# Two transformer blocks in fp32 on one core: high and low operand parts joined into one product in three projections

## What was changed

The high and low parts of the activation operand lie side by side for each contraction step, so that `up`, `uv` and `fup` multiply the weights' high part by both in one product of 512 columns; the product with the weights' low part stays at 256 columns and is added to the second half. These groups are split in two of 256 output features, each with four contraction steps per weight tile. PSUM then holds two partial results per feature: VectorE scales each, and adds them (three operations of 512 columns per half group, where one of 1024 per group was). The buffers that receive them are doubled (`craws`, `frls`). The scaling of `x` between the blocks is issued a piece per weight tile, ahead of other work, once its factor is known.

```diff
+    def paired(name, w, col):
+        group(("half",) + name, w, 0, col, 256, 16, kc=4)
+        group(name, w, 0, col + 256, 256, 16, kc=4)
...
-            group(("up", g), "w_up", 0, 512 * g, 512, 16)
-            group(("uv", g), "w_up", 0, FF1 + 512 * g, 512, 16)
+            paired(("up", g), "w_up", 512 * g)
+            paired(("uv", g), "w_up", FF1 + 512 * g)
...
-            group(("fup", g), "w_ffn_up_2", 0, 512 * g, 512, 16)
+            paired(("fup", g), "w_ffn_up_2", 512 * g)
...
-        hh = sb("hh", [128, 16, T], FR)
-        hl = sb("hl", [128, 16, T], FR)
-        gh = sb("gh", [128, 16, T], FR)
-        gl = sb("gl", [128, 16, T], FR)
+        hs = sb("hs", [128, 16, 2, T], FR)
+        gs = sb("gs", [128, 16, 2, T], FR)
+        hh, hl, gh, gl = hs[:, :, 0, :], hs[:, :, 1, :], gs[:, :, 0, :], gs[:, :, 1, :]
...
-        ug, uv, cth, craw = al(1024, 4), al(1024, 4), al(1024, 4), al(1024, 4)
+        ug, uv, cth = al(1024, 4), al(1024, 4), al(1024, 4)
+        craws = {"up": al(1024, 4), "uv": al(1024, 4)}
+        pair1 = al(512, 2)
...
-        frl = al(1024, 4)
+        frls = [al(1024, 4), al(1024, 4)]
+        pair2 = al(512, 2)
...
+                            elif n == 256:
+                                both = (hs if kind_of(name) in ("up", "uv") else gs)[:, o + k, :, :].rearrange("p w t -> p (w t)")
+                                for f in range(2):
+                                    to, c = psum(name)[:, 512 * f:512 * f + 512], slice(128 * f, 128 * f + 128)
+                                    pe.mm(to, sh[:, q, c], both, first, False)
+                                    mm = pe.mm(to[:, 256:512], sl[:, q, c], ah, False, last)
...
             def relu(g):
-                yield
-                a.wait_ge(*evicted(("fup", g)))
+                frl = frls[g % 2]
+                yield
+                a.wait_ge(dve_step, ("scaled", ("fup", g)))
...
+            def evict_pair(name, buf, other):
+                dst = buf[:, 0:2, :] if name[0] == "half" else buf[:, 2:4, :]
+                ps = psum(name).rearrange("p (f w t) -> p f w t", f=2, w=2)
+                v.wait_ge(tile_done, end[name])
+                v.tt(dst, ps[:, :, 1, :], bc(rb, 2), ALU.mult).then_inc(dve_step)
+                v.tt(other, ps[:, :, 0, :], bc(rb, 2), ALU.mult).then_inc(dve_step, ("evict", name))
+                v.tt(dst, dst, other, ALU.add).then_inc(dve_step, ("scaled", name))
...
-                evict_scaled(name, craw)
+                evict_pair(name, craw, pair1)
...
             def relu(g):
-                if g:
-                    v.wait_ge(act_step, ("fh", g - 1))
-                evict_scaled(("fup", g), frl)
+                frl = frls[g % 2]
+                evict_pair(("fup", g), frl, pair2)
...
-                    lanes[2] += [drive("lora"), drive("scale")]
+                    lanes[2] += [scale_when_known(), drive("lora")]
...
+                elif kind == "half":
+                    first.insert(0, thread)
...
+            def scale_when_known():
+                yield [(dve_step, ("rb", 2))]
+                first.append(drive("scale"))
...
             for g in range(12):
                 if g < 11:
+                    group(("half", "up", g))
                     group(("up", g))
+                    group(("half", "uv", g))
                     group(("uv", g))
...
                 if g < 16:
+                    group(("half", "fup", g))
                     group(("fup", g))
```

More of the change, by code:

```diff
@@ L454, in build @@
         at = nc.sbuf_base
-        hh = sb("hh", [128, 16, T], FR)
-        hl = sb("hl", [128, 16, T], FR)
-        gh = sb("gh", [128, 16, T], FR)
-        gl = sb("gl", [128, 16, T], FR)
-        assert nc.sbuf_base == at + 4 * 4 * 16 * T
-        hf, lf, gf = [nc.alloc_sbuf_tensor_at(name, [128, n], F, offset=at + 4 * o)
-                      for name, n, o in (("hf", 4096, 0), ("lf", 4096, 4096), ("gf", 8192, 8192))]
+        hs = sb("hs", [128, 16, 2, T], FR)
+        gs = sb("gs", [128, 16, 2, T], FR)
+        hh, hl, gh, gl = hs[:, :, 0, :], hs[:, :, 1, :], gs[:, :, 0, :], gs[:, :, 1, :]
+        assert nc.sbuf_base == at + 2 * 4 * 32 * T
+        hf, gf = [nc.alloc_sbuf_tensor_at(name, [128, 32 * T], F, offset=at + 4 * o) for name, o in (("hf", 0), ("gf", 32 * T))]
         AR = 21804
@@ L510, in build @@
         ends = [top[:, 0:1024], top[:, 1024:2048], top[:, 2048:3072], top[:, 2048:3072]]
-        upper = [gf[:, 2048:3072], gf[:, 3072:4096], gf[:, 6144:7168], gf[:, 7168:8192]]
+        upper = [gf[:, o:o + 1024] for o in (4096, 5120, 6144, 7168)]
         norms = [Norm("in", "ln1", (gh, gl), ends), Norm("ln2", "ln2", (hh, hl), ends),
@@ L530, in build, with kind_of @@
                    "pool": 2, "fup": 3, "pg": 4}
+        def kind_of(name):
+            return name[1] if name[0] == "half" else name[0]
         def operand(name):
+            if name[0] == "half":
+                return operand(name[1:])
             kind = name[0]
@@ L566, in build @@
         mt0 = wbase + 1280
-        hl_f, hh_f = lf[:, 0:2048], hf[:, 0:2048]
+        hl_f, hh_f = hf[:, 2048:4096], hf[:, 0:2048]
         mtmp = Area(ar[:, mt0:AR])
@@ L589, in build @@
             gset.append(b)
-        ga = [four(b[:, o:o + 1024]) for b in (hf, lf) for o in (2048, 3072)]
+        ga = [four(hf[:, o:o + 1024]) for o in (4096, 5120, 6144, 7168)]
         al = Area(ar[:, :])
-        ug, uv, cth, craw = al(1024, 4), al(1024, 4), al(1024, 4), al(1024, 4)
+        ug, uv, cth = al(1024, 4), al(1024, 4), al(1024, 4)
+        craws = {"up": al(1024, 4), "uv": al(1024, 4)}
+        pair1 = al(512, 2)
         wfa = W("ln1")
@@ L629, in build @@
         al = Area(ar[:, rbase + 6404:AR])
-        psets.append(pair_set(Area(gf[:, 2048:4096], gf[:, 6144:8192]), al))
+        psets.append(pair_set(Area(gf[:, 4096:6144], gf[:, 6144:8192]), al))
         kr = [al(256), gf[:, 6656:6912]]
@@ L633, in build @@
         assert rest.shape[1] >= 1024
-        psets.append(pair_set(Area(hf[:, 0:2048], lf[:, 1536:2048]), Area(lf[:, 0:1536], gf[:, 6912:8192], rest)))
+        psets.append(pair_set(Area(hf[:, 0:2048], hf[:, 3584:4096]), Area(hf[:, 2048:3584], gf[:, 6912:8192], rest)))
         home, former = {}, {}
         al = Area(ar[:, :])
-        frl = al(1024, 4)
+        frls = [al(1024, 4), al(1024, 4)]
+        pair2 = al(512, 2)
         al = Area(ar[:, :])
@@ L681, in weights @@
                                     mm = pe.mm(to, al[:, c], sh[:, q, :], False, last)
+                            elif n == 256:
[4 more added lines that the diff above has]
+                                    mm = pe.mm(to[:, 256:512], sl[:, q, c], ah, False, last)
+                                    if q < kc - 1 or f == 0:
+                                        yield
                             else:
@@ L902, in pool @@
                 pe.wait_ge(loaded[f"pw{wi}"], 0)
-                b, pd = banks.take(pe, ("pool", wi)), two(gf[:, 512 * wi:512 * wi + 512])
+                b, pd = banks.take(pe, ("pool", wi)), two(gf[:, 1024 * wi:1024 * wi + 512])
                 mms([(b[:, 256 * f:256 * f + 256], pw[wi % 2][:, k, 128 * f:128 * f + 128], pd[:, k, :], f == 0 and k == 0,
@@ L1332, in conv_up @@
                 g, val = name[1], name[0] == "uv"
-                dst, base = (uv, n44 + 4 * g) if val else (ug, 4 * g)
+                dst, base, craw = (uv if val else ug), (n44 if val else 0) + 4 * g, craws[name[0]]
                 yield
-                a.wait_ge(*evicted(name))
+                a.wait_ge(dve_step, ("scaled", name))
                 if g:
@@ L1660, in evict_scaled, with evict_half @@
                 v.tt(dst, four(psum(name)), bc(rb, 4), ALU.mult).then_inc(dve_step, ("evict", name))
+            def evict_pair(name, buf, other):
[5 more added lines that the diff above has]
+                v.tt(dst, dst, other, ALU.add).then_inc(dve_step, ("scaled", name))
+            def evict_half(name, buf):
+                evict_pair(name, buf, pair2 if name[1] == "fup" else pair1)
+                yield
             def evict_qk(g):
@@ L1978, in pool @@
                 u, w = pool_u[wi // 2][:, f0:f0 + 2, :], 2 << wi
-                pd = two(gf[:, 512 * wi:512 * wi + 512])
+                pd = two(gf[:, 1024 * wi:1024 * wi + 512])
                 yield
@@ L2144, in vector_program @@
             progs |= {("epi", ("fup", g)): relu(g) for g in range(16)} | {("epi", ("pg", g)): gate(g) for g in range(3)}
+            progs |= {("epi", ("half", n, g)): evict_half(("half", n, g), craws[n]) for n in ("up", "uv") for g in range(11)}
+            progs |= {("epi", ("half", "fup", g)): evict_half(("half", "fup", g), frls[g % 2]) for g in range(16)}
             return progs
@@ L2454, in epilogue @@
                     until((dve_step, "rbn"))
-                elif kind in norm_of and kind != "lora":
-                    while not known((dve_step, ("rb", norm_of[kind]))):
```

(2 more changed lines are left out.)

## The computation

```python
# block 1
h = rms_norm(x, ln2)
u = causal_dwconv(h @ w_up, ffn_conv, ffn_conv_bias)     # 2048 -> 2 x 5632
u_gate, u_val = jnp.split(u, 2, axis=-1)
x = x + (jax.nn.silu(u_gate) * u_val) @ w_down
x = rms_norm(x, final_norm)
# block 2 ... (pool and RWKV-7 mixing) ...
h2 = rms_norm_2(x, mlp_norm)
x = x + jnp.square(jax.nn.relu(h2 @ w_ffn_up)) @ w_ffn_down   # 2048 -> 8192 -> 2048
```

## Baseline

| | before |
|---|---|
| time, median of 3 runs | 3005.17 us (3000.43 to 3006.7) |
| profiled execution: time, span | 2999.01 us, 2997.2 us |
| TensorE busy / VectorE busy / ScalarE busy | 97% / 63% / 49% |
| chain that ended last: TensorE, VectorE, ScalarE | 84%, 7%, 4% |
| mean granted TensorE clock | 0.985 |

### Profiler output for the unedited kernel

The page is one execution under the profiler, slowest core; times in us unless marked ns, Lnnn a source line. Parts: engine busy times, 40 slices in busy tenths (PEclk is TensorE's granted clock), DMA queues, the critical chain, the costliest instruction groups (busy, mean ns, idle before and its releaser), DMA issues.

```text
span 2997.2 us, 54743 instructions
## 1 busy us (share of the span) xinstructions
PE 2914.5 (97%) x23504; PEld 2848.6 (95%) x23504; DVE 1891.2 (63%) x2130; ACT 1464.3 (49%) x1891; POOL 175.4 (6%) x143
## 2 busy tenths in 40 slices
PE   8999999999999999999999999999899999999998
PEld 8988899999999999999998998898899999999997
DVE  6467765456566666666667667557655555655565
ACT  5356555444454444444446556554544444444454
POOL 1010110000000000000001012021000000000000
PEclk9999999999999999999999999989999999999999
DMA  6534423555555555555555532313465666566654
GB/s 216 186 117 153 157 90 104 183 184 174 191 176 190 183 177 189 184 183 177 182 186 158 170 92 85 113 50 97 133 183 183 184 183 183 183 181 185 183 175 134
DMA packets 134979, 482.19 MB, mean 161 GB/s; under 512 B 14896, under 2 KB 18352, under 8 KB 134608
## 3 DMA queue, kind: packets, MB, share of 16 engines
q1 hardware_dynamic: 134736, 478.68, 50.5%
HBM read 476.53 MB, written 2.10 MB: 160 GB/s over the span
## 4 chain that ended last, share of the span: by engine, by line
PE 84%; DVE 7%; ACT 4%; issue 3%; DMA 1%; POOL 0%; DVEq 0%; SPq 0%; ACTq 0%; POOLq 0%
PE psm L187 76%; PE psb L187 7%; ACT ar L203 2%; DVE ar L225 2%; DVE ar L215 1%; DVE slo L215 1%; DMA raw<-in_w_in 1%; PE psb L190 1%; ACT shi L203 1%; DVE x L215 1%; DVE gl L225 0%; ACT L203 0%; DVE ar L229 0%; ACT hh L203 0%; ACT gf L203 0%
## 5 line engine op out<-in xcount | busy, mean ns | idle before, releaser
L215 DVE TENSOR_TENSOR slo<-raw,shi 128x1024 fp32r<-128x1024 f32 (+1 forms) x901 | 1128.5, 1258 | 711.6 <-ACT shi L203 710.5
L203 ACT ACTIVATE shi<-raw 128x1024 fp32r<-128x1024 f32 (+1 forms) x901 | 947.6, 1054 | 1157.7 <-PE psm L187 980.7
L187 PE MATMUL psm<-gh,shi 128*128 128x256 f32 x3664 | 1051.8, 287 | 18.9 <-DVE slo L215 15.3
L187 PE MATMUL psm<-gl,shi 128*128 128x256 f32 x3664 | 1040.7, 284 | 0.0
L187 PE MATMUL psm<-gh,slo 128*128 128x256 f32 x3664 | 1040.6, 284 | 0.0
L187 PE MATMUL psm<-hh,shi 128*128 128x256 f32 x3408 | 977.5, 287 | 18.2 <-DVE slo L215 9.7
L187 PE MATMUL psm<-hl,shi 128*128 128x256 f32 x3408 | 967.8, 284 | 0.0
L187 PE MATMUL psm<-hh,slo 128*128 128x256 f32 x3408 | 967.7, 284 | 0.0
L187 PEld LDWEIGHTS psm<-gh,shi 128*128 128x128 f32 x3664 | 706.5, 193 | 26.7 <-DVE slo L215 16.5
L187 PEld LDWEIGHTS psm<-gl,shi 128*128 128x128 f32 x3664 | 706.3, 193 | 1.0 <-issue 0.3
L187 PEld LDWEIGHTS psm<-gh,slo 128*128 128x128 f32 x3664 | 705.7, 193 | 0.3
(11 more groups left out here) (199 smaller groups left out, 1322.2 us busy)
## 6 DMA issues: line engine op xcount, KB each, us to landing
raw<-in_w_in SPq DMA_DIRECT2D x240, 512.0 KB, 3.7
raw<-in_w_up SPq DMA_DIRECT2D x176, 512.0 KB, 4.0
raw<-in_w_ffn_up SPq DMA_DIRECT2D x128, 512.0 KB, 4.1
raw<-in_w_ffn_down SPq DMA_DIRECT2D x128, 512.0 KB, 3.6
raw<-in_w_down SPq DMA_DIRECT2D x88, 512.0 KB, 3.8
raw<-in_w_out SPq DMA_DIRECT2D x64, 512.0 KB, 3.7
raw<-in_w_ple_gate SPq DMA_DIRECT2D x32, 512.0 KB, 3.9
raw<-in_w_branch_b SPq DMA_DIRECT2D x16, 512.0 KB, 3.5
```

What stands on the lines that cost most here:

```text
L187: return self.issued(self.eng and self.eng.matmul(out, lhs, rhs, start=start, stop=stop, skip_group_check=True), cost)
L203: return self.issued(self.eng and self.eng.activation(out, in_, fn, scale=scale, **kw), cost)
L215: return self.issued(self.eng and self.eng.tensor_tensor(out, a, b, op), self.cost(out))
```

## A guess before measuring

The prediction took TensorE to bound the kernel wherever the change acts, and summed 3005.2 - 35.0 (joined products) + 2 (evictions) - 3 (spread scaling) = 2969.2 us; it predicted 2969 us, between 2957 and 2986.

## On the chip

The kernel needs nearly the same time, 0.37% less.

The changed kernel takes 2991.91 us (median of 9 runs, 2985.66 to 2996.93), the kernel before 3002.2 us beside it (9 runs, 2998.94 to 3006.7): a ratio of 0.9963, 95% interval 0.9953 to 0.9973. It is faster by some 10 us, where 36 us were forecast.

What follows compares the result with a forecast made beforehand.

Steps and rivals of the forecast that it cites:

- TensorE bounds the kernel wherever the change acts: Gated and squared-ReLU feed-forward: TensorE busy for all 60 us at clock 1.00, two thirds of it in the touched operations' products.
- A joined pair therefore costs 224.6 instead of 239.0 ns, 14.4 ns less: In up, uv and fup, two 256-column products become one of 512; 2,432 joined pairs save 35.0 us.
- VectorE pays up to 3.3 us more for the eviction of a group, it fits, and 2 us are charged: 38 groups' evictions add up to 125 us on VectorE; idle time and four weight buffers absorb it, 2 us charged.
- The forecast's 2.9 us per 60 us for one group in 46: VectorE's added work per 60 us with one group in 46 us, set against 21 and 25 us idle.
- The scaling of `x` between the blocks, spread over the weight tiles, gives 3 us back: Where TensorE waits 9.3 us for split weights and is busy 21.81 of 25 us, spread scaling returns 3 us.
- The way to slower, 3045 us by low halves of the weights coming late after every half group: Eviction triplets delay low halves; TensorE waits some 1 us after each of 76 half groups, 3045 us; chance of slower 0.04.

## Looking back

### Why the gain was a third of the forecast

Main cause: multiplying the weights' high part by both operand parts in one product of 512 columns, instead of two of 256, saved 6.6 ns each time, where 14.4 were forecast. Three 256-column products took 360.0 ns, the 512-column one and the 256-column one behind it (a pair, below) 353.4 ns. 2,432 pairs x 6.6 ns are 16 us instead of 35. With the joined product alone taken back and all else kept, the kernel took 3002.8 us, 1.0008 of the kernel before (0.9997 to 1.0019): without the joining no gain is left.

Of the 16 us the kernel's time shows 10 (3002.2 to 2991.9 us). In the profiled executions two places behind the halved groups lost 9.9 us (4.95 and 4.9), and two others gained 3.5 us each. So the mis-sized pair explains 19 of the 26 us that were missing; the rest is the price of the halved groups, charged at 2 us, less what those two places gained, and part of it is not resolved by the runs.

- **"TensorE bounds the kernel wherever the change acts": right.** In the steady stretches it is busy for 44 of 44 us before and after, at a granted clock of 1.00 (2.4 GHz). The three operations have two thirds of the time in the gated feed-forward (two of three 23.04-us groups) but only half in the second block's (one of two), which changes no term of the sum.
- **"A joined pair therefore costs 224.6 instead of 239.0 ns, 14.4 ns less" (two products with the weights' high part made one), 35.0 us in all: the step that failed.** It took the rates of products in streams of one size and supposed that they add when sizes alternate. By their starts, 256-column products come every 120.0 ns and 512-column products every 226.7 ns, so 13.3 ns was there to be had. The other 1.1 ns a pair (2.7 us) came from dividing a stretch by its count, which includes products that lie only partly in it. The alternation of one wide and one narrow product took 353.4 ns rather than 346.7, which lost 6.7 ns a pair, 16.3 us. 35.0 less 2.7 less 16.3 is the 16 us that the groups' lengths show (23.04 us before, 22.61 after). The kernel before had shown a sign of it: its first 512-column products behind 256-column ones start 233, 236, 228, 233 and 230 ns apart, before the rate settles at 227. That it is the mixing is shown by exclusion. With the narrow product sent to another place in PSUM a pair still took 353.3 ns. With both products wide they came every 226.7 ns in the same place of the kernel. With all of them narrow, operand parts and PSUM halves changing just as often, they came every 120.0 ns. And with the same products in another order the pair got cheaper: 348.4 ns in twos, 349.2 ns in eights, where the kernel took 2981.77 us, 0.9933 of the kernel before (0.9916 to 0.9950). What in TensorE makes it so stays open; a weight load stands before every product in all of these kernels, so the load and the product aren't separated either.
- **VectorE pays up to 3.3 us more for the eviction of a group, it fits, and 2 us are charged: right in the steady stretches, too small elsewhere.** An eviction became six operations of 0.69 us where one of 1.22 us was, 2.9 us more a group, and TensorE lost nothing to it there. (The forecast's 2.9 us per 60 us for one group in 46 should have been 4.3 by its own 3.3 us; it would have fitted as well.) Two places did lose.
  - The first up group of the second block, behind a norm. It took 28.13 us before and was evicted at its end; halved, its first eviction comes after 16 us and needs the norm by then, while the norm's input comes some 18 us into the group in both kernels. It took 32.58 us, and TensorE waited 2.1 us for that input, where the kernel before did not wait for it. The five experiments that keep the half groups and the amount of work (the product with the low part narrow) show the same wait, 2.3 to 7.1 us, and took 31.0 to 37.0 us. With the joined product alone taken back it is there too (3.7 us of 34.2), so the joining is not its cause. The clock has the other share: a mean of 0.89 over 32.5 us, where it was 1.00, is an estimated 3.6 us of full-speed time; in all, the group waited 4.6 us where 2.8 were waited before. That the halving causes it is read from the order of the work, not tested by joining the groups again.
  - Between the second and the third up group, 73.2 us against 69.1. TensorE waits 2.5 us in the down group for VectorE's additions to `x`, and not at all in the kernel before; the same wait is 0.8 us with the joined product taken back and 2.0 to 2.5 us in the four others that keep the amount of work. They took 70.2 (joined product taken back), 70.3, 70.6, 73.3 and 73.6 us. The kernels at 73 us also have a wait of 0.8 to 1.3 us for a low half and a mean granted clock of 0.98 in this stretch; those at 70 us have neither. With both products wide, which gives VectorE 29.0 us for each group instead of 22.6, TensorE did not wait for `x`. So the added evictions did cost TensorE time here.

  A gain of 3.5 us between the second and the fourth group of the output projection (104.1 us before, 100.6 after) isn't the change's for certain: with the products sorted in eights the same stretch took 104.2 us, at a mean granted clock of 0.82 as before, against 0.86 in the changed kernel.
- **The scaling of `x` between the blocks, spread over the weight tiles, gives 3 us back: the right size.** Its stretch took 78.2 us against 81.6 before, and 82.9 us with the scaling alone put back; every kernel that keeps the spread scaling needed 77.8 to 78.3 us. The times of the whole kernels (2994.05 us with it put back, 2991.91 us without) are too close to confirm it.
- **The way to slower, 3045 us by low halves of the weights coming late after every half group: did not happen in the steady stretches.** VectorE waited for ScalarE before the low halves (103 us in a stretch of 400), so it had time to spare. One such wait of 0.8 us, in the second up step of the changed kernel, is new.

The Trainium skill's page "TensorE: Matmul & The Clock Gate", section "Back-to-back issue gap", gives N / 2.4 + 2.5 ns as the isolated gap of a matmul at the full clock. By that rule three 256-column products take 327.5 ns and a pair 325.0 ns, a gain of 6 us in all (an estimate from the page). The trace shows N / 2.4 + 13.3 ns for both sizes, so the measurement decides. The same section of the Trainium skill says that in a stream of weight loads and matmuls both set the spacing, and gives about 131 ns for 512 columns as the sustained rate; the trace has 226.7 ns in a stream with a weight load for every product, and the measurement decides here too. For the lower clock the section gives N / 1.2 ns; the 640 ns between pairs of 768 columns at 1.2 GHz agree, and neither the constant nor the loss from mixing shows there.

### What to carry to other kernels

Price a merged instruction from the start-to-start times of a stream in which it stands as it will stand, among the same neighbours; two rates of unmixed streams need not add, and 6.7 of 13.3 ns went that way here. Where sizes must be mixed, try the order of the products: two wide and then two narrow took 5 ns a pair less than one and one, for no extra work. When groups become shorter, look at the first one behind every late value (here a norm), since its eviction needs that value earlier. And don't take the mean idle time of an engine as proof that its added work fits everywhere: VectorE idled a third of the time and still made TensorE wait 2.5 us in one group.

### What the runs showed of the hardware

- 32-bit products on the full array at 2.4 GHz: 120.0 ns for 256 columns and 226.7 ns for 512, each in an unmixed stream with a weight load for every product. That is 13.3 ns above the columns' own time for both.
- One wide and one narrow in turn: 353.4 ns, in a pattern of 1060 ns for three pairs. Two and two: 696.8 ns for four products. Eight and eight: 2.79 us for sixteen, where the wide ones settle to 227 ns only from the sixth on.
- At 1.2 GHz the pair took 640 ns, 768 columns and nothing more.
